# Spreading the pieces of a key stream over the units of a projection and into the attention behind it

## The chip, the cores and the metric

One core of a Trainium2 chip runs the whole program. The metric is the device time of one launch in microseconds (us), the median of three runs.

## The reference, cut to what matters

One layer of a decoder runs for a prompt of 1024 tokens and for 8 samples of 4 new tokens each. What the change touches is the first third of it:

```
z = rms_norm(x) @ w_in            # 2560 columns: q | k | v | a | gate
u = a * sigmoid(gate); c = causal_dwconv(u, 31 taps) ; layer_norm; silu
prompt:  dilated sliding-window attention over its own k, v
sample:  the same over [cached k, v (2048 rows) ; new k, v]; of the 2048 cached
         rows only 384 old (dilation 16) and 512 near ones can be seen
mk, mv = rms_norm(mem) @ w_mk, w_mv
```

Output projection, cross-attention and a gated feed-forward follow and are not touched. All data are float32; a product is computed as three matmuls of rounded high and low parts.

## The kernel before

**Units.** The weights are streamed as units of 128 output columns (512 KB) into a ring of `SLOTS` = 4 buffers at `RING`. `weight(u)` on the SyncE queue (SP) waits until unit u-4 has been multiplied and issues the load of unit u. ScalarE rounds it (`whi`, L698), VectorE makes the rest (`wlo`, L1914), TensorE multiplies (L1311). Units 0 to 7 are w_mk. In units 8 to 23 the eight gate and a units of w_in alternate with the eight of w_mv. Units 24 to 27 are k, 28 to 31 v, 32 to 35 q. `LAST_IN` is 35, and `XFIRST` = 36 is the first unit of w_out.

**Convolution.** Between its `wlo` instructions VectorE works off a fixed list of 124 taps (L1901 and L2007, 128x1024 each): 9 behind each gate or a unit from unit 10 on, 6 behind each k, v and q unit. The taps of a channel tile need the a unit of it. `low_to` is always some units ahead: at w_in unit u before 24 it first makes `wlo` up to u+3, so that the taps stand behind the arrival of unit u+3's weights. When the last tap is done, the mean over channels goes to TensorE between the chunks of q unit 33, and the normalisation follows.

**Key stream.** The cached keys of the samples have to be turned for TensorE. That is done in `PIECES` = 32 pieces (4 for each of 8 batches) in three stages, each two-buffered:

- `turn_keys(p)`, L510 and L511: two DMA transposes of 16-bit halves into `HALVES`. It waits until `part_keys(p-2)` has landed.
- `part_keys(p)`, L520: four DMAs from `HALVES` to `PLANES`. It waits for the turn of p and for the join of p-2.
- The join of p on GpSimd (POOL, L679): two copies from `PLANES` to `WORDS`, once the parting of p has landed.
- `keep_keys(p)`, L526: one DMA stores `WORDS` to `keys_turned` in HBM. It waits for the join of p.

`key_stream(p)` issues turn p, part p-1, keep p-2, in this order. `PIECES_AT` says how many such steps follow on the load of a unit: one in units 8 to 23, sixteen in units 24 to 33; what is left is drained behind unit 34. Then come the loads of the mask tables `wt` and `ws`.

**Windows.** `window(n)` loads a batch's turned keys (`cached_t`, 1792 KB) or cached values (`cached`) into one of three buffers at `PLACES`. The order is keys of batches 0 to 3, values of 0 to 3, then the other four. SP issues windows 0 and 1 when unit 35 is multiplied and window 2 after the last use of the convolution's sums; behind it stand the stores of V and of the convolution state (L579 to L585), and behind these window 3. The attention on TensorE is a written-out order of 64 prompt steps with the samples' key products at fixed places in it: TensorE stops at a key product whose window is missing. Of the last three buffers' places, the one at 160064 is also where `HALVES` and `PLANES` lie.

Of the kernel before, what the change touches and what calls it, by code (L numbers as in the profile page):

```python
# [9 lines left out]
U16 = mybir.dt.uint16  # L10
# [3 lines left out]
P = 128  # L14
D = 1024
NT = D // P
# [27 lines left out]
KEYS = OLD + NEAR  # L44
# [61 lines left out]
class Signals:  # L106
# [14 lines left out]
    def mark(self, name, key, by=1):  # L121
        n = SHARED.get(name, name)
        self.now[n] = self.now.get(n, 0) + by
        assert (name, key) not in self.noted, (name, key)
        self.noted[name, key] = self.now[n]
        return self.sem(name), by
# [5 lines left out]
def layout(nc, ctx, A, O, counts):  # L132
    S = Signals(nc, ctx, counts)
    mark, at = S.mark, S.reached
# [3 lines left out]
    def place(name, off, shape, dt=F32):  # L138
        return nc_at(name, shape, dt, offset=base + off)
# [37 lines left out]
    RING = TAB + 8704  # L177
    SLOTS = 4
# [3 lines left out]
    wt = place("wt", TAB, [P, SEQ])  # L182
    ws = place("ws", TAB + 4096, [P, SBW])
# [4 lines left out]
    def mn(name, off, shape, dt=F32):  # L188
        return place(name, MAIN + off, shape, dt)
# [19 lines left out]
    stage_f = mn("stage_f", 146656, [P, 3, P])  # L209


    PLACES = (47104, 160064, 119808)
    cached = [mn(f"cached{i}", o, [P, KTILES, AW]) for i, o in enumerate(PLACES)]
    cached_t = [mn(f"cached_t{i}", o, [P, AT, KEYS]) for i, o in enumerate(PLACES)]
    HALVES = [mn(f"HALVES{i}", 160064 + 3584 * i, [P, 2, KEYS], U16) for i in range(2)]
    PLANES = [mn(f"PLANES{i}", 160064 + 7168 + 3584 * i, [P, 2, KEYS], U16) for i in range(2)]
    WORDS = [place(f"WORDS{i}", TAB + 3584 * i, [P, KEYS]) for i in range(2)]
    ATT = mn("ATT", 20480, [P, AT, NTOK])
    Pp = [mn("Pp0", 0, [P, 2, SEQ]), mn("Pp1", 8192, [P, 2, SEQ]), place("Pp2", RING + 8192 * (SLOTS - 1), [P, 2, SEQ])]
    PT = mn("PT", 38912, [P, 2, SEQ])  # L220
# [97 lines left out]
    XFIRST = unit_of[XU[0]]  # L318
# [9 lines left out]
    LAST_IN = unit_of["q", AT - 1]  # L328
# [39 lines left out]
        return n, n % len(cached)  # L368

    PIECES = AT * BD  # L370
    PIECES_AT = {u: 1 for u in range(NT, 3 * NT)}
    PIECES_AT.update({3 * NT + i: n for i, n in enumerate((2, 1, 2, 2, 1, 2, 1, 2, 2, 1))})

    def batch_slot(r):

# [87 lines left out]
    def _(sp):  # L463
        def load(dst, src, name, key=0):
            sp.dma_start(dst, src).then_inc(*mark(name, key, 16))  # L465

        def weight(u):
            if u >= SLOTS:
                sp.wait_ge(*at("unit", u - SLOTS))
            w, nk = units[u]  # L470
            load(raw[u % SLOTS][:, 0:nk, :], w, f"raw{u % SLOTS}", u)
# [7 lines left out]
        def window(n):  # L479

            kind, b = ORDER_W[n]
            dst, name = cached[n % len(cached)], f"cached{n % len(cached)}"
            if kind == "k":
                for k in range(2, AT):
                    sp.wait_ge(*at(f"kept{k % 2}", AT * b + k))
                load(cached_t[n % len(cached)][:, :, :], A["keys_turned"][b], name, (n, OLD // P - 1))
                return
            rows = A["cache_win_v"][0, b].rearrange("s h d -> s (h d)")
            load(dst[:, OLD // P:, :], rows[WB - NEAR:WB, :].rearrange("(a p) n -> p a n", p=P), name, (n, "near"))
            for a in range(OLD // P):  # L490
                load(dst[:, a, :], rows.rearrange("(g r) n -> g r n", r=16)[a * 32:(a + 1) * 32, 0:4, :], name, (n, a))
# [21 lines left out]
        def part_keys(p):  # L513

            sp.wait_ge(*at(f"turned{p % 2}", (p, "old")))
            if p >= 2:
                sp.wait_ge(*at("joined", (p - 2, 1)))
            for e in range(2):
                for h in range(2):
                    sp.dma_start(PLANES[p % 2][DH * e:DH * e + DH, h, :], HALVES[p % 2][h:P:2, e, :]).then_inc(*mark(f"planes{p % 2}", (p, e, h), 16))  # L520

        def keep_keys(p):

            b, k = divmod(p, AT)
            sp.wait_ge(*at("joined", (p, 1)))
            sp.dma_start(A["keys_turned"][b, :, k, :], WORDS[p % 2][:, :]).then_inc(*mark(f"kept{p % 2}", p, 16))  # L526

        def key_stream(p):

            if p < PIECES:  # L530
                turn_keys(p)
            if 0 <= p - 1 < PIECES:
                part_keys(p - 1)
            if 0 <= p - 2 < PIECES:
                keep_keys(p - 2)

        load(ident[:, :], A["identity"], "ident")
        for i in range(MT):
# [4 lines left out]
                load_x(i)  # L543
            weight(g + 1)
        p = 0
        for u in range(SLOTS, XFIRST + SLOTS - 1):
            weight(u)
            if SLOTS <= u < SLOTS + BD:
                gather_old(u - SLOTS)
            for _ in range(PIECES_AT.get(u, 0)):  # L550
                key_stream(p)
                p += 1
            if u == XFIRST - 2:
                for p in range(p, PIECES + 2):
                    key_stream(p)
            if u == XFIRST - 1:
                for i in range(2):
                    sp.wait_ge(*at(f"kept{i}", PIECES - 2 + i))
                load(wt[:, :], A["prompt_bias"], "tables", "p")
                load(ws[:, :], A["sample_bias"], "tables", "s")  # L560
            if u == SLOTS + 1:
                load(stage_p[0:KW * CT, 1, :], A["conv_w"].rearrange("a t (k p) -> (a t k) p", p=P), "states", "cw")
                load(stage_p[0:3 * FT, 2, :], A["ffn_conv_w"].rearrange("a t (k p) -> (a t k) p", p=P), "states", "fw")
                ffn_rows = A["state_ffn_conv"].rearrange("a b t (k p) -> (a b t k) p", p=P)
                for i in range(3):
                    n = min(P, 16 * FT - i * P)
                    load(stage_f[0:n, i, :], ffn_rows[i * P:i * P + n, :], "states", ("f", i))
                for i in range(2):
                    load(stage_u[:, i, :], A["state_conv"].rearrange("a b t c -> (a b t) c")[i * 120:(i + 1) * 120, :], "states", ("u", i))

        sp.wait_ge(*at("unit", LAST_IN))
        window(0)
        window(1)
        sp.wait_ge(*at("csq_used", 2 * CH - 1))
        sp.wait_ge(*at("cn", (CONV_ORDER[CH - 1], CT - 1)))
        window(2)
        sp.wait_ge(*at("ztok", ("v", AT - 1, 2)))
        for t in range(TT):
            sp.dma_start(O["win_v_p"][0, 0, t * P:(t + 1) * P].rearrange("s h d -> s (h d)"), V[:, t, :]).then_inc(*mark("v_out", t, 16))  # L579
# [6 lines left out]
        for n in range(len(cached), 2 * BD):  # L586
            kind, b = ORDER_W[n - len(cached)]
# [27 lines left out]
        for t in range(NX):  # L615
# [28 lines left out]
            n = t - MEMK0 - 1  # L644
# [3 lines left out]
            n = t - MEMK0 - 17  # L648
# [3 lines left out]
            n = 2 * (t - MEMV0 - 4) + 4  # L652
# [10 lines left out]
    @block.gpsimd  # L663
    def _(pool):
        pool.memset(ones_d[:, :], 1.0 / D).then_inc(*mark("const", "od"))
        pool.memset(ones_c[:, :], 1.0 / CC).then_inc(*mark("const", "oc"))
        pool.memset(eps[:, :], EPS).then_inc(*mark("const", "eps"))
        pool.memset(carry[:, :, :], 0.0).then_inc(*mark("const", "carry"))
        pool.memset(ssx[:, :, :], 1.0).then_inc(*mark("const", "all"))
        pool.wait_ge(*at("h1t", (2, NT - 1)))  # L670
        pool.memset(U[:, :, 0:PAD], 0.0).then_inc(*mark("pads", 0))
        def join_keys(p):

            pool.wait_ge(*at(f"planes{p % 2}", (p, 1, 1)))
            if p >= 2:
                pool.wait_ge(*at(f"kept{p % 2}", p - 2))
            words = WORDS[p % 2][:, :].bitcast(U16).rearrange("p (n h) -> p h n", h=2)
            for h in range(2):
                pool.tensor_copy(words[:, h, :], PLANES[p % 2][:, h, :]).then_inc(*mark("joined", (p, h)))  # L679

        for p in range(PIECES):
            join_keys(p)
        pool.wait_ge(*at("unit", LAST_IN))
        pool.memset(QW[:, :, :], 0.0).then_inc(*mark("qzw0", 0))
        pool.memset(QO[:, :, :, :], 0.0).then_inc(*mark("qzw0", 1))
# [3 lines left out]
    def _(act):  # L689
# [200 lines left out]
        def mix_attended(c, m):  # L890
            act.activation(op_hi[SLOT["mix", c]][:, m, :], ATT[:, m, c * CW:(c + 1) * CW], ACT.Copy, scale=g_of("g_out_attn", m)).then_inc(*mark("op_hi", ("mix", c, m)))

        def att_square(j, k):
            c, n = CONV_ORDER[j], j * AT + k
            if n >= 4:
                act.wait_ge(*at("asq_used", n - 4))
            act.activation(SQA[n % 4][:, :], ATT[:, k, c * CW:(c + 1) * CW], ACT.Square).then_inc(*mark("asq", n))

# [1000 lines left out]
    def _(dve):  # L1899
# [224 lines left out]
        def sample(g, r):  # L2124
# [23 lines left out]
            if r == GROUP + 15:  # L2148
                dve.wait_ge(*at("sot", g))
                for b in range(4):  # L2150
                    v = bank[5][:, b * P:(b + 1) * P].rearrange("p (k y) -> p k y", y=32)
                    cols = slice(SEQ + (4 * g + b) * TD, SEQ + (4 * g + b + 1) * TD)
                    for e in range(2):
                        rows = slice(64 * e, 64 * e + 64)
                        dve.tensor_copy(ATT[rows, :, cols], v[rows, :, 8 * b + 4 * e:8 * b + 4 * e + 4]).then_inc(*mark("satt", (g, b, e)))

# [29 lines left out]
        def attended(s):  # L2186
            i, hp = STEPS[s]
            dve.wait_ge(*at("pv", s))
            dve.tensor_copy(ATT[:, hp, i * P:(i + 1) * P], bank[4][:, 0:P]).then_inc(*mark("att", s))

# [352 lines left out]
```

## Time and profile before

| | |
|---|---|
| median of 3 runs | 1786.0 us (1782.61 to 1787.22) |
| the profiled execution: its own time | 1790.85 us |
| its span on the core | 1789.0 us |
| mean granted TensorE clock | 0.982 of full speed |
| TensorE matmul busy | 1695.5 us (95%) |
| VectorE busy | 1149.4 us (64%) |
| ScalarE busy | 859.5 us (48%) |
| GpSimd busy | 113.9 us (6%) |

The shares are means over stages with different limits. Until about 386 us the input projection runs, until about 560 us the attention, and then the three long products. Where VectorE, SP or a DMA sets the pace can only be read from the stage itself. Times in rows are from the start of the span.

### The profile page before, as it was taken

Reading aid. Unit: us, or ns where it says so; the run is one execution under the profiler, and the core shown is the slowest. Engines: PE = TensorE matmul, PEld = TensorE weight load, DVE = VectorE, ACT = ScalarE, POOL = GpSimd, SP = SyncE. Lnnn points to the kernel's source line nnn. Section 1 sums busy time; section 2 is a strip of 40 time slices with the busy share of each in tenths; the row PEclk is TensorE's granted clock in tenths of the full one; section 3 lists DMA queues with packets and bytes.
Section 4 is the critical chain, followed back from the end, with each engine's and each line's share of the span. In section 5 each row is a group of like instructions: output and inputs, shape, how many; then the busy total and the mean of one; then the engine's idle time right before and its main releaser. Section 6 shows DMA issues by size and latency. Waiting matters only on the chain.

```text
span 1789.0 us, 29561 instructions
## 1 busy us (share of the span) xinstructions
PE 1695.5 (95%) x11614; PEld 1582.2 (88%) x11614; DVE 1149.4 (64%) x2050; ACT 859.5 (48%) x1616; POOL 113.9 (6%) x76
## 2 busy tenths in 40 slices
PE   7989858998999999999998999999999999999998
PEld 6988858875567999988778989999999999999998
DVE  5399998876775787434467567654576533676633
ACT  7312022374666766655456455443545533655433
POOL 0244443100000000000000000000000000000000
PEclk9999979999999999999999899999999999999999
DMA  9999999449423545544444334444445544444543
GB/s 316 255 242 225 210 221 237 119 157 340 166 84 106 163 148 165 165 123 125 144 128 118 95 107 132 139 131 141 134 138 153 148 133 141 132 139 145 149 134 102
DMA packets 417824, 284.02 MB, mean 159 GB/s; under 512 B 69675, under 2 KB 392353, under 8 KB 415887
## 3 DMA queue, kind: packets, MB, share of 16 engines
q1 hardware_dynamic: 412840, 273.31, 53.8%
q10 hardware_dynamic: 4847, 8.83, 1.5%
q8 instruction: 93, 1.52, 0.4%
q14 instruction: 44, 0.36, 0.1%
HBM read 226.97 MB, written 32.48 MB: 145 GB/s over the span
## 4 chain that ended last, share of the span: by engine, by line
PE 68%; SPq 10%; DMA 8%; DVE 8%; ACT 4%; issue 3%; DVEq 0%; ACTq 0%
PE bank L1311 64%; DMA PLANES<-HALVES 6%; PE bank L1308 4%; SPq L520 3%; SPq L511 2%; SPq L510 2%; DVE C L1901 1%; ACT whi L698 1%; SPq L465 1%; DVE wlo L1914 1%; DVE cv L1901 1%; DMA cached_t<-keys_turned 0%; DMA raw<-in_w_mk_dram 0%; DVE Pp L1905 0%; DVE Y L1901 0%
## 5 line engine op out<-in xcount | busy, mean ns | idle before, releaser
L1914 DVE TENSOR_TENSOR wlo<-raw,whi 128x1024 fp32r<-128x1024 f32 (+1 forms) x312 | 378.7, 1216 | 264.1 <-ACT whi L698 263.8
L1311 PE MATMUL bank<-op_hi,whi 128*128 128x352 f32 x1632 | 541.0, 331 | 4.9 <-DVE wlo L1914 2.8
L1311 PE MATMUL bank<-op_hi,wlo 128*128 128x352 f32 x1632 | 526.8, 323 | 0.0
L1311 PE MATMUL bank<-op_lo,whi 128*128 128x352 f32 x1632 | 525.8, 322 | 0.0
L698 ACT ACTIVATE whi<-raw 128x1024 fp32r<-128x1024 f32 (+1 forms) x312 | 325.3, 1043 | 407.5 <-DMA raw<-in_w_in_dram 149.7
L1311 PEld LDWEIGHTS bank<-op_hi,whi 128*128 128x128 f32 x1632 | 308.5, 189 | 14.7 <-issue 10.0
L1311 PEld LDWEIGHTS bank<-op_lo,whi 128*128 128x128 f32 x1632 | 309.8, 190 | 0.6
L1311 PEld LDWEIGHTS bank<-op_hi,wlo 128*128 128x128 f32 x1632 | 308.1, 189 | 0.0
L1901 DVE SCALAR_TENSOR_TENSOR C<-U,cw,C 128x1024 f32<-128x1024 f32 x120 | 185.9, 1549 | 3.7
L1311 PE MATMUL bank<-h1hi,whi 128*128 128x352 f32 x480 | 161.5, 336 | 15.8 <-DVE wlo L1914 15.8
L1311 PE MATMUL bank<-fhi,whi 128*128 128x352 f32 x528 | 171.1, 324 | 0.0
L1311 PE MATMUL bank<-fhi,wlo 128*128 128x352 f32 x528 | 170.8, 323 | 0.0
L1311 PE MATMUL bank<-h1hi,wlo 128*128 128x352 f32 x480 | 157.5, 328 | 0.0
L1311 PE MATMUL bank<-h1lo,whi 128*128 128x352 f32 x480 | 157.3, 328 | 0.0
L679 POOL COPY WORDS<-PLANES 128x896 uint16<-128x896 uint16 x64 | 111.8, 1790 | 157.1 <-DMA PLANES<-HALVES 157.1
L1311 PEld LDWEIGHTS bank<-h1hi,whi 128*128 128x128 f32 x480 | 93.0, 194 | 17.8 <-issue 17.1
L1311 PEld LDWEIGHTS bank<-fhi,wlo 128*128 128x128 f32 x528 | 99.8, 189 | 0.0
L1311 PEld LDWEIGHTS bank<-fhi,whi 128*128 128x128 f32 x528 | 99.3, 188 | 0.0
L1311 PEld LDWEIGHTS bank<-h1lo,whi 128*128 128x128 f32 x480 | 93.2, 194 | 0.6
L1311 PEld LDWEIGHTS bank<-h1hi,wlo 128*128 128x128 f32 x480 | 92.7, 193 | 0.0
L1311 PE MATMUL bank<-flo_a,whi 128*128 128x352 f32 x264 | 84.9, 322 | 0.0
L1901 DVE SCALAR_TENSOR_TENSOR cv<-aext,fw,cv 128x352 f32<-128x352 f32 (+2 forms) x176 | 81.0, 491 | 3.9
(284 smaller groups left out, 2234.3 us busy)
## 6 DMA issues: line engine op xcount, KB each, us to landing
raw<-in_w_up_dram SPq DMA_DIRECT2D x132, 512.0 KB, 3.8
raw<-in_w_down_dram SPq DMA_DIRECT2D x48, 512.0 KB, 4.0
PLANES<-HALVES SPq DMA_DIRECT2D x128, 112.0 KB, 3.5
keys_turned<-WORDS SPq DMA_DIRECT2D x32, 448.0 KB, 3.8
cached_t<-keys_turned SPq DMA_DIRECT2D x8, 1792.0 KB, 9.9
raw<-in_w_out_dram SPq DMA_DIRECT2D x24, 512.0 KB, 4.1
raw<-in_w_xq_dram SPq DMA_DIRECT2D x24, 512.0 KB, 4.1
raw<-in_w_xo_dram SPq DMA_DIRECT2D x24, 512.0 KB, 4.1
```

Of the source, the lines that this page charges most:

```text
L465: sp.dma_start(dst, src).then_inc(*mark(name, key, 16))
L510: sp.dma_start_transpose(t[:, :, OLD:KEYS], near).then_inc(*mark(name, (p, "near"), 16))
L511: sp.dma_start_transpose(t[:, :, 0:OLD], A["keys_old"][b].bitcast(U16)[:, cols]).then_inc(*mark(name, (p, "old"), 16))
L520: sp.dma_start(PLANES[p % 2][DH * e:DH * e + DH, h, :], HALVES[p % 2][h:P:2, e, :]).then_inc(*mark(f"planes{p % 2}", (p, e, h), 16))
L679: pool.tensor_copy(words[:, h, :], PLANES[p % 2][:, h, :]).then_inc(*mark("joined", (p, h)))
L698: act.activation(whi[v % SLOTS][:, 0:nk, :], raw[v % SLOTS][:, 0:nk, :], ACT.Copy).then_inc(*mark("w_hi", v))
L1308: return pe.transpose(out, in_, ident[r:r + n, r:r + n])
L1311: return pe.matmul(out, lhsT, rhs, start=first, stop=last, skip_group_check=shared)
L1901: return dve.scalar_tensor_tensor(out=out, in0=in0, scalar=scalar, in1=in1, op0=op0, op1=op1)
L1914: dve.tensor_tensor(wlo[v % SLOTS][:, 0:nk, :], raw[v % SLOTS][:, 0:nk, :], whi[v % SLOTS][:, 0:nk, :].bitcast(F32), ALU.subtract).then_in ...
```

## The change

The first two stages are issued in the opposite order (keep p-2, part p-1, turn p). Fewer steps stand beside the units: 25 in units 8 to 35, at most one in each, none in 11, 17 and 21. Five more steps follow on the load of unit 35, then the tables and a sixth; window 0 follows when unit 35 is multiplied, then three last steps, and only behind them windows 1 and 2. The place at 160064 becomes window 2's. The last four pieces are joined in `WORDS2` and `WORDS3`, which lie in the ring's slots 0 and 1, after units 32 and 33 are multiplied. The loads of units 36 to 38 move behind window 2 and the last stores of the stream.

```diff
-    PLACES = (47104, 160064, 119808)
+    PLACES = (47104, 119808, 160064)
...
+    WORDS += [place("WORDS2", RING, [P, KEYS]), place("WORDS3", RING + 5504, [P, KEYS])]
...
-    PIECES_AT = {u: 1 for u in range(NT, 3 * NT)}
-    PIECES_AT.update({3 * NT + i: n for i, n in enumerate((2, 1, 2, 2, 1, 2, 1, 2, 2, 1))})
+    LATE = PIECES - 4
+    PIECES_AT = {u: 1 for u in (*range(NT, 3 * NT, 2), 9, 13, 15, 19, 23, *range(3 * NT, XFIRST))}
+
+    def words_of(p):
+        return WORDS[p % 2 + (2 if p >= LATE else 0)]
...
         def key_stream(p):
 
+            if 0 <= p - 2 < PIECES:
+                keep_keys(p - 2)
+            if 0 <= p - 1 < PIECES:
+                part_keys(p - 1)
             if p < PIECES:
                 turn_keys(p)
-            if 0 <= p - 1 < PIECES:
-                part_keys(p - 1)
-            if 0 <= p - 2 < PIECES:
-                keep_keys(p - 2)
...
-        for u in range(SLOTS, XFIRST + SLOTS - 1):
+        for u in range(SLOTS, XFIRST):
...
-            if u == XFIRST - 2:
-                for p in range(p, PIECES + 2):
-                    key_stream(p)
-            if u == XFIRST - 1:
-                for i in range(2):
-                    sp.wait_ge(*at(f"kept{i}", PIECES - 2 + i))
-                load(wt[:, :], A["prompt_bias"], "tables", "p")
-                load(ws[:, :], A["sample_bias"], "tables", "s")
...
+        while p < LATE + 2:
+            key_stream(p)
+            p += 1
+        for i in range(2):
+            sp.wait_ge(*at(f"kept{i}", LATE - 2 + i))
+        load(wt[:, :], A["prompt_bias"], "tables", "p")
+        load(ws[:, :], A["sample_bias"], "tables", "s")
+        key_stream(LATE + 2)
         sp.wait_ge(*at("unit", LAST_IN))
         window(0)
-        window(1)
+        for p in range(LATE + 3, PIECES + 2):
+            key_stream(p)
         sp.wait_ge(*at("csq_used", 2 * CH - 1))
         sp.wait_ge(*at("cn", (CONV_ORDER[CH - 1], CT - 1)))
+        window(1)
+        sp.wait_ge(*at("joined", (PIECES - 1, 1)))
         window(2)
+        for u in range(XFIRST, XFIRST + SLOTS - 1):
+            for i in range(2):
+                sp.wait_ge(*at(f"kept{i}", PIECES - 2 + i))
+            weight(u)
...
+            if p in (LATE, LATE + 1):
+                pool.wait_ge(*at("unit", LAST_IN - 3 + p % 2))
```

## Rows read from the trace of the kernel before

**Rows 1.** Chain of waits, around 85 us: start, us, what held it.

```profile
80.93 1.28 SPq L511
84.16 3.12 DMA PLANES<-HALVES
87.30 1.25 SPq L510
```

**Rows 2.** Timeline of SP's queue, one step: start us, us, what is issued.

```profile
82.31 2.45 SPq L520 DMA_DIRECT2D PLANES<-HALVES  x4
84.80 0.59 SPq L526 DMA_DIRECT2D keys_turned<-WORDS  x1
85.45 0.45 SPq L465 DMA_DIRECT2D raw<-in_w_mv_dram  x1
```

**Rows 3.** Busy time by stretch: us, PE, PEld, DVE, ACT, POOL (instructions), clock, DMA, GB/s.

```profile
94.00:219.00 125.00, 109.15 (x690) 107.87 (x689) 121.11 (x92) 20.96 (x39) 56.09 (x30) 0.96 1.02 227
235.00:245.00 10.00, 1.78 (x7) 1.78 (x8) 9.82 (x7) 3.36 (x7) 3.41 (x2) 0.50 1.01 286
...
219.00:347.00 128.00, 102.48 (x630) 99.80 (x630) 117.91 (x84) 30.69 (x63) 46.34 (x26) 0.91 0.85 210
347.00:386.00 39.00, 36.62 (x214) 34.19 (x213) 29.89 (x52) 23.93 (x48) 0.07 (x1) 1.00 0.10 28
```

**Rows 4.** VectorE: taps by line (ns min/median/max), groups, 60 to 390 us, and timeline.

```profile
L1901 DVE SCALAR_TENSOR_TENSOR C<-U,cw,C x120: 1269/1285/2235, 96.0 to 345.9; 128x1024 f32<-128x1024 f32 x120
...
L1901 DVE SCALAR_TENSOR_TENSOR C<-U,cw,C 128x1024 f32<-128x1024 f32 x120 | 185.9, 1549 | 3.7
L1914 DVE TENSOR_TENSOR wlo<-raw,whi 128x1024 fp32r<-128x1024 f32 x27 | 37.1, 1393 | 24.5 <-ACT whi L698 24.5
...
92.51 1.23 DVE L1914 TENSOR_TENSOR wlo<-raw,whi 128x1024 fp32r<-128x1024 f32 x1 [8.04 <-ACT whi L698]
...
315.56 1.23 DVE L1914 TENSOR_TENSOR wlo<-raw,whi 128x1024 fp32r<-128x1024 f32 x1 [7.99 <-ACT whi L698]
...
337.98 9.21 DVE L1901 SCALAR_TENSOR_TENSOR C<-U,cw,C 128x1024 f32<-128x1024 f32 x7
```

**Rows 5.** Timeline of GpSimd: joins; 28 run from the second row to the third.

```profile
87.34 2.33 POOL L679 COPY WORDS<-PLANES 128x896 uint16<-128x896 uint16 x2 [5.32 <-DMA PLANES<-HALVES]
96.53 3.92 POOL L679 COPY WORDS<-PLANES 128x896 uint16<-128x896 uint16 x2 [6.86 <-DMA PLANES<-HALVES]
...
324.93 4.38 POOL L679 COPY WORDS<-PLANES 128x896 uint16<-128x896 uint16 x2 [1.12 <-DMA PLANES<-HALVES]
```

**Rows 6.** Timeline of TensorE: units 8 and 10, and unit 26 behind a stop.

```profile
60.15 0.43 PE L1311 MATMUL bank<-h1hi,whi 128*128 128x352 f32 x1
...
71.55 0.33 PE L1311 MATMUL bank<-h1hi,wlo 128*128 128x352 f32 x1
...
87.40 0.32 PE L1311 MATMUL bank<-h1hi,wlo 128*128 128x352 f32 x1
...
243.22 0.39 PE L1308 MATMUL bank<-ident,KT 128*32 128x128 f32 x1 [14.04 <-ACT KS L764]
...
256.56 0.33 PE L1311 MATMUL bank<-h1hi,wlo 128*128 128x352 f32 x1
```

**Rows 7.** Timeline of SP's queue where the attention begins.

```profile
385.90 5.10 SPq L465 DMA_DIRECT2D cached_t<-keys_turned  x3
391.05 5.85 SPq L579 DMA_DIRECT2D out_dram<-V  x8
...
407.68 0.36 SPq L465 DMA_DIRECT2D cached_t<-keys_turned  x1
```

**Rows 8.** Timeline of TensorE: the key product of batch 3.

```profile
416.57 3.21 PE L1311 MATMUL bank<-cached_t,QW 128*32 128x512 f32 x16 [4.62 <-DMA cached_t<-keys_turned]
```

**Rows 9.** DMA issues by line: count, KB each, median us to landing.

```profile
PLANES<-HALVES SPq DMA_DIRECT2D x128, 112.0 KB, 3.5
...
out_dram<-V SPq DMA_DIRECT2D x8, 256.0 KB, 12.4
```

More of the change, by code:

```diff
@@ L525, in keep_keys @@
             sp.wait_ge(*at("joined", (p, 1)))
-            sp.dma_start(A["keys_turned"][b, :, k, :], WORDS[p % 2][:, :]).then_inc(*mark(f"kept{p % 2}", p, 16))
+            sp.dma_start(A["keys_turned"][b, :, k, :], words_of(p)[:, :]).then_inc(*mark(f"kept{p % 2}", p, 16))
         def key_stream(p):
+            if 0 <= p - 2 < PIECES:
+                keep_keys(p - 2)
+            if 0 <= p - 1 < PIECES:
+                part_keys(p - 1)
             if p < PIECES:
                 turn_keys(p)
-            if 0 <= p - 1 < PIECES:
-                part_keys(p - 1)
-            if 0 <= p - 2 < PIECES:
-                keep_keys(p - 2)
         load(ident[:, :], A["identity"], "ident")
@@ L676, in join_keys @@
                 pool.wait_ge(*at(f"kept{p % 2}", p - 2))
-            words = WORDS[p % 2][:, :].bitcast(U16).rearrange("p (n h) -> p h n", h=2)
+            if p in (LATE, LATE + 1):
+                pool.wait_ge(*at("unit", LAST_IN - 3 + p % 2))
+            words = words_of(p)[:, :].bitcast(U16).rearrange("p (n h) -> p h n", h=2)
             for h in range(2):
```

## The prediction

> **What bounds the kernel now.** I read the chain of waits first, then each engine's timeline between 40 and 420 us; the change touches nothing behind that, unless it shifts it. From about 48 to 303 us the chain repeats one pattern [rows 1]: turn p (1.24 + 1.28 us of issue) waits until the parting of p-2 has landed, 3.12 us after its last issue here. The 28 joins that follow such partings start at 96.53 to 324.93 us [rows 5], 8.5 us apart on average. A step holds SP's queue for 2.5 + 2.45 + 0.59 us, and a weight for 0.45 [rows 1, 2]. The weights stand in the same queue, so a weight comes when the stream lets it.
>
> Who suffers is read by stretch. From 94 to 219 us VectorE is busy 121.1 of 125 us and from 219 to 347 us 117.9 of 128 [rows 3]: the taps are nearly the limit by themselves. VectorE idles on a late weight for 8.04 us before the first tap and for 7.99 us late among them [rows 4]. A quieter loss is inside the busy time. A tap takes 1285 ns in the median but up to 2235, and the long ones fall on joins. A join's pair of copies takes 2.33 us when VectorE stands and 3.9 to 4.4 us beside taps [rows 5]. The 120 taps sum to 185.9 us (mean 1549 ns), 31.7 us over 120 times the median; the 27 `wlo` of this time average 1393 ns where the undisturbed one takes 1.23 us, another 4.4 us [rows 4]. That is 36.1 us on 28 joins, **1.3 us a join**.
>
> The last tap ends at 347.2 us [rows 4]. From there TensorE has most of q units 33 to 35 left with the means between them, is busy 36.6 of 39 us at full clock [rows 3], and unit 35 ends when windows 0 and 1 are issued, at 385.9 [rows 7]. So 38.7 us lie between last tap and attention. In the attention TensorE stands 4.62 us for window 3: that was issued at 407.68, 21.8 us after window 0, behind the stores of V, and its product began at 416.57 [rows 7, 8]. Hence what moves the end is when the queue reaches window 3, not when the attention starts.
>
> **Part 1, the input stage.** The gain at the last tap has three terms.
>
> (a) The first tap. Unit 11 carries no step, so SP is free for unit 12 at about 66 us and takes it when unit 8 is multiplied, at 71.9 [rows 6]. Unit 13 follows one step later, at about 78 us, where it was 85.45 [rows 2]. The taps then start when unit 10 is multiplied, 87.7 [rows 6], instead of behind the `wlo` that ends at 93.7 [rows 4]: **-6.0**.
>
> (b) Idle. The later wait is 8.0 us [rows 4]. In the new order SP reaches keep p-2 first and waits for its join. Back to back, part issue to last of four 1.85, landing 3.5, join 2.3 to 4.0, keep 0.6 [rows 2, 5, 9] make 8.3 to 10 us a step, 9.8 beside taps, against 8.5 before. Followed through, weight 15 lands about 2 us and weight 17 about 2 to 5 us after VectorE wants them. From unit 18 on there is slack: later pairs have one step or need 15 us of taps, and in units 24 to 35 one step stands beside 12 to 13.5 us of work. I take 4.5 us of idle left: **-3.5** (bounds -8 and +5).
>
> (c) Joins. When unit 35 is issued 23 pieces have been joined; the queue then drains at 9 to 10 us a piece while the taps have some 30 us to go, so three more. Three of these 26 fall before the first tap: 23 joins against 28, 5 x 1.3 = **-6.5**.
>
> Sum -16.0, last tap near 331. TensorE is not in the way: a unit takes 11.7 us [rows 6] plus 1.4 of turning rows, so unit 31 is done near 298 and unit 33's first chunk near 316. But it then stands some 15 us for the mean. Behind the 14.04 us stop at 243.2 a unit took 13.6 us instead of 11.7 [rows 6], with the granted clock down at half, 1.2 GHz, from 235 to 245 us [rows 3]: **+1.9**. The attention could begin at 385.9 - 14.1 = 371.8.
>
> **Part 2, what is put between.** The tables are issued after step 29, near 298 + 53 = 351 us and land before 360: hidden by the q units. The waits of `WORDS2` and `WORDS3` are for units 32 and 33, done 20 us before: nothing. Step 30 ends near 359, so SP then stands for unit 35, and three steps remain. They are on the path, because windows 1, 2, the V stores and window 3 are behind them. From unit 35's end: window 0 0.4; keep 29 0.6; part 30 1.85 to its last issue; landing; join 2.35; keep 30 0.6; part 31 1.85; landing 3.5; join 2.35; keep 31 0.6 [rows 2, 5, 7, 9]. The first landing is the unknown, since part 30 is issued right behind a window of 1792 KB. By the nearest rows it is 3.5 us, or 12.4 as for the V stores behind three windows [rows 9]. One window is a third of that: 3.5 + 8.9/3 = 6.5. Sum **20.6**, bounds 17.6 and 26.5.
>
> The Trainium skill (DMA: Bandwidth & Descriptors, Queues, rings and completion order) says that descriptors of one ring are consumed in ring order on each DMA engine. By that part 30 waits out the whole window, 8.9 us from issue to product [rows 7, 8], and the sum is near 21; if small transfers slipped past it, it would be 17.6. The 12.4 us of the V stores speak for the ring.
>
> From there to window 3 little differs. Before, the V stores began 5.15 us after window 0 [rows 7]; now window 1 goes first, then keep 31 must land (3.5 us from issue as a parting does, 2.9 left) before three weight loads of 0.45, so they begin at +4.3: **-0.9**. The products of windows 1 and 2 come well before window 3's, and the prompt steps between fit too. TensorE stands there longer, but at the same steps.
>
> **Sum.** -16.0 + 1.9 + 20.6 - 0.9 = +5.6 us at window 3's product. Behind it both kernels do the same. Two joins fall into the attention, at most 2 x 1.3 us of VectorE while TensorE stands for windows anyway: nothing. The DMA engines, at 0.85 to 1.02 of their time now [rows 3], will be less full and land weights and partings sooner; for that I take 0.6 off: +5, so 1790.85 + 5 in the profiled execution (span 1794), and **1791 us** against the median of 1786, which lies 4.9 us under the profiled one.
>
> **Rivals.**
> 1. *The balance tips to faster.* No weight is late, and partings land in 3.5 us even behind the window: -6 - 8 - 6.5 + 1.9 + 17.6 - 0.9 = -1.9. If joins also meet VectorE in its gaps, which a 2.33 us join shows to be possible [rows 5], another 3 to 7 us: 1777 to 1781. Against it: VectorE is busy 95% of the time with taps that no order of SP shortens. It decides once the gain at the last tap exceeds 25 us.
> 2. *The new order holds weights back.* Keep first makes each step wait out its join in front of the next weight. If a step costs 11 us beside taps, weights 13 to 23 are late one after the other, the idle stays at 8 us and the first tap gains 3: -3 - 6.5 + 1.9 + 20.6 - 0.9 = +12.1, 1798. For it: joins of 4.4 us [rows 5]; against it: three units carry no step. It decides at steps above 10.3 us.
> 3. *Nothing visible:* gain and drain cancel within a microsecond or two, 1786. That is the lower half of my own case.
>
> **How the numbers follow.** 0.3% is 5.4 us, about what a measurement here can tell from no change. My case (0.55, 1784 to 1797) lies around the upper edge: 0.36 within, 0.19 above. Rival 1 0.22, nearly all faster; rival 2 0.19, slower; 0.04 elsewhere. Faster 0.21, within 0.40, slower 0.39. The range 1778 to 1802 takes in the bounds of the drain and most of both rivals.
>
> **What the profile after would show.** Last tap near 331 and unit 35's end near 372; window 0 issued then, windows 1 and 2 some 20 us later, near 392; TensorE idle over 10 us before the second key product and 5 to 10 us before the fourth, which begins near 422; from there the same distance to the end. The prediction is wrong if the tables arrive after 372, if window 1 is issued less than 16 us after window 0, or if the last tap ends before 322 or after 340.

## The result, and the profile after

The change made the kernel slower: 1799.12 us median (1795.88 to 1804.52) against 1786.0, ratio 1.0078 with a 95% interval of 1.0057 to 1.0100: a small loss, but clear of the noise. The profiled execution took 1799.32 us, its span is 1797.5 us.

Busy time by stretch of the changed kernel, as in [rows 3]:

```profile
94.00:219.00 125.00, 111.90 (x724) 110.79 (x724) 119.29 (x91) 26.39 (x51) 44.75 (x24) 0.97 0.77 206
219.00:347.00 128.00, 113.55 (x680) 109.09 (x679) 122.76 (x106) 31.76 (x66) 40.42 (x22) 0.93 0.72 172
347.00:386.00 39.00, 22.16 (x133) 20.58 (x131) 18.85 (x23) 21.19 (x39) 9.55 (x8) 0.83 0.74 201
```

Up to 347 us TensorE does more than before (724 and 680 matmuls where it did 690 and 630); from 347 to 386 it does much less, 133 against 214. Over the three stretches it is the same work (1537 and 1534), done earlier: the gain of the input stage is there. It is given back directly behind, where TensorE stands.

VectorE of the changed kernel, groups and timeline, as in [rows 4]:

```profile
L1914 DVE SCALAR_TENSOR_TENSOR C<-U,cw,C 128x1024 f32<-128x1024 f32 x120 | 177.6, 1480 | 3.7
L1927 DVE TENSOR_TENSOR wlo<-raw,whi 128x1024 fp32r<-128x1024 f32 x26 | 37.9, 1471 | 11.6 <-ACT whi L711 11.6
...
89.10 12.86 DVE L1914 SCALAR_TENSOR_TENSOR C<-U,cw,C 128x1024 f32<-128x1024 f32 x8
...
316.41 10.68 DVE L1914 SCALAR_TENSOR_TENSOR C<-U,cw,C 128x1024 f32<-128x1024 f32 x7
...
392.56 0.19 DVE L2132 COPY QW<-QT 64x64 f32<-64x64 f32 x1 [24.22 <-POOL QO L698]
```

The taps (the first 8 of them stand in the third row) start at 89.1 instead of about 96 us and end at 327.1 instead of 347.2 [rows 4]. The last row is what I had not seen: VectorE stands 24.22 us for a memset (an instruction that fills a buffer with one value, here zero) on GpSimd.

GpSimd (three rows) and then the queue of SP and TensorE at the attention, as in [rows 5], [rows 7] and [rows 8]:

```profile
381.64 2.27 POOL L692 COPY WORDS<-PLANES 128x896 uint16<-128x896 uint16 x2 [14.61 <-DMA PLANES<-HALVES]
389.10 2.27 POOL L692 COPY WORDS<-PLANES 128x896 uint16<-128x896 uint16 x2 [5.19 <-DMA PLANES<-HALVES]
391.28 1.00 POOL L697 MEMSET QW<- 128x1088 f32 x1
...
369.67 0.34 SPq L469 DMA_DIRECT2D cached_t<-keys_turned  x1
370.05 0.43 SPq L530 DMA_DIRECT2D keys_turned<-WORDS  x1
370.58 2.44 SPq L524 DMA_DIRECT2D PLANES<-HALVES  x4
...
391.39 0.33 SPq L530 DMA_DIRECT2D keys_turned<-WORDS  x1
396.42 1.06 SPq L469 DMA_DIRECT2D cached_t<-keys_turned  x2
397.61 10.26 SPq L469 DMA_DIRECT2D raw<-in_w_out_dram  x3
407.92 6.94 SPq L590 DMA_DIRECT2D out_dram<-V  x8
...
420.21 0.36 SPq L469 DMA_DIRECT2D cached_t<-keys_turned  x1
...
393.33 0.34 PE L1324 MATMUL bank<-KT,QO 128*32 128x32 f32 x8 [22.68 <-DVE QO L2134]
...
428.59 3.21 PE L1324 MATMUL bank<-cached_t,QW 128*32 128x512 f32 x16 [9.76 <-DMA cached_t<-keys_turned]
```

Unit 35 is done and window 0 issued at 369.67, the stream's last store follows at 391.39, windows 1 and 2 at 396.42, window 3 at 420.21. Its product begins at 428.59, 12.0 us later than before [rows 8]. From there to the end of the span it is 1368.9 us; in the profiles of the experiments below 1365.8 to 1371.6, in that of the kernel before 1372.4. So the place of this one product tells the time of an execution to within some 7 us. The profiled execution of the kernel before took 4.9 us more than its median, so the two profiles are only 8.5 us apart where the medians are 13.1.

### The profile page after: what moved, and what is told of

Its sections match the earlier page's. It is cut to its first block, busy times and chain, and to the rows that moved or that the text cites. A ratio compares the mean times of both kernels' runs of the same rounds, so it can differ in the third digit from the quotient of the medians.

```text
span 1797.5 us, 29564 instructions
## 1 busy us (share of the span) xinstructions
PE 1693.1 (94%) x11614; PEld 1578.5 (88%) x11614; DVE 1148.2 (64%) x2050; ACT 860.0 (48%) x1616; POOL 109.5 (6%) x76
## 4 chain that ended last, share of the span: by engine, by line
PE 67%; issue 15%; POOL 6%; DVE 5%; ACT 3%; SPq 2%; DMA 1%; POOLq 0%; DVEq 0%; ACTq 0%
PE bank L1324 63%; POOL WORDS L692 6%; PE bank L1321 4%; SPq L469 1%; ACT whi L711 1%; DVE cv L1914 1%; DVE wlo L1927 1%; DMA raw<-in_w_mk_dram 0%; DMA cached_t<-keys_turned 0%; DVE Y L1914 0%; DVE Pp L1918 0%; SPq L590 0%; ACT wide L725 0%; DVE op_lo L1914 0%; DVE XT L2299 0%
## 5 line engine op out<-in xcount | busy, mean ns | idle before, releaser
L1914 DVE SCALAR_TENSOR_TENSOR C<-U,cw,C 128x1024 f32<-128x1024 f32 x120 | 177.6, 1480 | 3.7
L692 POOL COPY WORDS<-PLANES 128x896 uint16<-128x896 uint16 x64 | 107.5, 1723 | 223.7 <-DMA PLANES<-HALVES 223.7
L1324 PEld LDWEIGHTS bank<-h1hi,whi 128*128 128x128 f32 x480 | 92.6, 193 | 13.7 <-issue 13.1
```

Of the source, the lines that this page charges most:

```text
L1324: return pe.matmul(out, lhsT, rhs, start=first, stop=last, skip_group_check=shared)
L1914: return dve.scalar_tensor_tensor(out=out, in0=in0, scalar=scalar, in1=in1, op0=op0, op1=op1)
```

## The experiments

Each ratio is to the kernel before, timed beside that run; its median was 1784.4 us beside the first four runs below, 1784.8 beside the next four and 1782.3 and 1783.0 beside the last ones. So compare ratios, where the runs stand in different groups. The changed kernel itself stands at 1.0078.

**memset_early.** The two memsets were the last thing in GpSimd's program; now they stand in front of the last two joins.

```diff
         for p in range(PIECES):
+            if p == PIECES - 2:
+                pool.wait_ge(*at("unit", LAST_IN))
+                pool.memset(QW[:, :, :], 0.0).then_inc(*mark("qzw0", 0))
+                pool.memset(QO[:, :, :, :], 0.0).then_inc(*mark("qzw0", 1))
             join_keys(p)
-        pool.wait_ge(*at("unit", LAST_IN))
-        pool.memset(QW[:, :, :], 0.0).then_inc(*mark("qzw0", 0))
-        pool.memset(QO[:, :, :, :], 0.0).then_inc(*mark("qzw0", 1))
```

> The changed kernel, with the two GpSimd memsets of QW and QO taken from behind the last two joins to in front of them (behind unit 35). Theory A (window 3 is the gate; the memsets cost only because the convolution's last square sum stands behind them on VectorE and holds window 1 back from 391.7 to 396.4 us): attention starts near 372 us, window 1 is issued at 392, window 3's product begins near 424 instead of 428.6, time 4 to 5 us less, about 1794.5. Theory B (the late start of the attention at 392 us is itself what the change costs): 12 us or more are won, 1787 or less. Theory C (neither, the queue behind window 1 takes the time whatever comes before): 1799.

Measured: 1794.17 us, ratio 1.0053 (1.0034 to 1.0072). Its timelines of SP and TensorE:

```profile
387.63 0.32 SPq L530 DMA_DIRECT2D keys_turned<-WORDS  x1
388.13 1.06 SPq L469 DMA_DIRECT2D cached_t<-keys_turned  x2
...
395.83 3.21 PE L1325 MATMUL bank<-cached_t,QW 128*32 128x512 f32 x16 [12.26 <-DMA cached_t<-keys_turned]
...
420.74 3.21 PE L1325 MATMUL bank<-cached_t,QW 128*32 128x512 f32 x16 [8.87 <-DMA cached_t<-keys_turned]
```

Window 1 now follows the last store after 0.5 us, not 5.03. VectorE goes on at 368.3, 24 us earlier than in the changed kernel, and only about 5 us of that reach the end, since TensorE then stands 12.26 us for window 1 and 8.87 for window 3. Window 3's product is 7.9 us earlier, 3.0 of them because unit 35 ended at 366.66 in this execution, 4.5 because of the memsets. The intervals of 1.0053 and 1.0078 overlap, so the times alone do not show the gain; the 4.5 us at window 1 do. Theory A holds and B falls: the late start of the attention is not what costs.

**old_order.** The order turn, part, keep put back in `key_stream`, the spreading kept.

> The changed kernel with the order inside a step put back (turn, part, keep), the spreading kept. Theory A (keep first makes a step wait out its join): steps back to back take 8.5 us instead of 9.5 to 10 beside taps, weights come earlier between 80 and 200 us, the last tap ends 0 to 4 us earlier, the three last steps take 19 instead of 22 us: about 1795. Rival (the new order is what spares VectorE or the weights): last tap later than 330 us and a time above 1802.

Measured: 1796.25 us, 1.0071 (1.0052 to 1.009): not told apart from the changed kernel. Its last tap ends, at the latest, when the first sum over channels starts, and the attention waits as long:

```profile
328.20 0.53 DVE L2097 TENSOR_TENSOR CSUM<-C 128x352 f32<-128x352 f32 x1
...
391.33 0.19 DVE L2132 COPY QW<-QT 64x64 f32<-64x64 f32 x1 [22.38 <-POOL QO L698]
```

The 19 to 20 us at the last tap come from the rest of the change, the spreading; the order within a step adds about 1 us at most to them once the steps are spread. The rival, a last tap later than 330 us, is out; theory A's earlier last tap did not come either.

**before_reversed.** The opposite: the kernel before with only the new order inside a step.

> The kernel before with only the order inside a step reversed (keep, part, turn). Theory A (a step then includes its join: 9.8 instead of 8.5 us beside taps, and the stream sets the pace of the weights): 30 steps take 25 to 40 us longer, the last tap ends near 375 to 385 us and the time is 1810 to 1825. Rival (steps are hidden beside taps and products anyway): within 5 us of 1786.

Measured: 1809.1 us, 1.0147 (1.0122 to 1.0171). The `wlo` group and the first sum over channels of its VectorE:

```profile
L1914 DVE TENSOR_TENSOR wlo<-raw,whi 128x1024 fp32r<-128x1024 f32 x27 | 34.5, 1288 | 50.1 <-ACT whi L698 50.1
...
369.26 0.52 DVE L2084 TENSOR_TENSOR CSUM<-C 128x352 f32<-128x352 f32 x1
```

Where one or two steps stand behind nearly every weight, the new order costs: VectorE idles 50.1 us on late weights instead of 24.5 [rows 4], the last tap comes 22 us later. The sign is theory A's and the size just under its lower edge.

**drain_first.** The changed kernel with the last three steps in front of window 0.

```diff
-        key_stream(LATE + 2)
+        for p in range(LATE + 2, PIECES + 2):
+            key_stream(p)
         sp.wait_ge(*at("unit", LAST_IN))
         window(0)
-        for p in range(LATE + 3, PIECES + 2):
-            key_stream(p)
```

> The changed kernel with the last three steps of the key stream in front of the wait for unit 35 and window 0, nothing else moved. Theory A (the end of the stream and what stands behind it set window 3): the stream no longer stands for unit 35 nor shares with window 0, its last store is issued near 384 instead of 391.4 us, windows 0 to 2 come at 384 to 390, window 3's product near 421, time about 1791.5. Rival (window 0's early issue is what keeps the attention going): window 0 comes 15 us later and the time rises above 1799.

Measured: 1785.2 us, 1.0008 (0.9994 to 1.0022). One edit takes back the whole loss. Its SP and TensorE:

```profile
362.69 2.40 SPq L524 DMA_DIRECT2D PLANES<-HALVES  x4
...
377.60 0.33 SPq L530 DMA_DIRECT2D keys_turned<-WORDS  x1
378.04 5.65 SPq L469 DMA_DIRECT2D cached_t<-keys_turned  x3
383.82 11.09 SPq L469 DMA_DIRECT2D raw<-in_w_out_dram  x3
...
406.78 0.36 SPq L469 DMA_DIRECT2D cached_t<-keys_turned  x1
...
415.17 3.21 PE L1323 MATMUL bank<-cached_t,QW 128*32 128x512 f32 x16 [11.38 <-DMA cached_t<-keys_turned]
```

The last store comes at 377.6 instead of 391.4, 13.8 us earlier where I expected 7.4: SP no longer stands for unit 35 before it parts piece 30 (362.69 instead of 370.58), and that parting has no window in front of it. Window 0 is issued 8.4 us later than in the changed kernel, and the first key product waits only 0.83 us for it (385.54). The edit moves several things at once: with the joins the memsets come earlier too (377.49 instead of 391.28), so the 13.4 us at window 3's issue are not the price of the stream alone.

**weights_late.** The changed kernel with the loads of units 36 to 38 behind window 7.

> The changed kernel, with the loads of units 36 to 38 taken from in front of the V stores to behind window 7, where SP issues them about 40 us later and long before their use. Theory A (these three loads stand on the path to window 3: 10.26 us of issue behind two windows, where my sum had 1.35): from window 1's issue to window 3's 18 to 20 us instead of 23.8, window 3's product near 424, time 4 to 5 us less, about 1794.5. Rival (the queue is full of windows anyway and only hands the wait on to the V stores, which then take 16 us as before): nothing won, 1798 to 1800.

Measured: 1794.1 us, 1.005 (1.0032 to 1.0069). SP's queue:

```profile
396.41 1.06 SPq L469 DMA_DIRECT2D cached_t<-keys_turned  x2
397.52 6.04 SPq L586 DMA_DIRECT2D out_dram<-V  x8
...
412.33 0.38 SPq L469 DMA_DIRECT2D cached_t<-keys_turned  x1
```

From window 1 to window 3 15.9 us instead of 23.8, and 6.8 us earlier at window 3's product (421.82). The first of the three loads is not used before 525 us; they cost about 5 us by standing in front of one that is waited for. Here too the intervals (1.005 and 1.0078) overlap, and the 7.9 us between windows 1 and 3 are the evidence. Theory A holds.

**before_late_stores.** The kernel before, with the V and convolution-state stores behind window 3.

> The kernel before, with the stores of V and of the convolution state behind window 3 instead of in front of it. Theory A (in the kernel before too the queue in front of window 3 sets the attention): TensorE no longer stands 4.62 us for window 3, its product starts near 412, time 3 to 5 us less, about 1781. Rival (DMA throughput is the limit, and stores behind window 3 delay the value windows by as much): 1784 to 1787.

Measured: 1779.98 us, 0.9972 (0.996 to 0.9984). TensorE of this run:

```profile
412.47 1.71 PE L1312 MATMUL bank<-cached_t,QW 128*32 128x512 f32 x16
```

The product of window 3 waits for nothing. The kernel before had the same gate, and 5 us to be had there, as theory A said.

**drain_weights and drain_weights_stores.** The moved drain with late weights, and with late stores as well.

> The run with the drain moved (last three steps in front of window 0), with the loads of units 36 to 38 behind window 7 as well. Theory A: from window 0 to window 3 21 to 23 us instead of 28.7, window 3's product near 409 instead of 415.2, time 6 us less than that run's 1785.2, about 1779. Rival (the queue hands the wait on to the V stores): 1784 to 1786.

> The changed kernel with all three moves: the last three steps of the stream in front of window 0, the loads of units 36 to 38 behind window 7, the V and state stores behind window 3. Theory A (window 3's issue is the gate): with it gone, the 15 us won by the input stage arrive; window 3 is issued at about 390 us, its product begins near 402 to 404 where the run with only the drain moved had 415.2, time 1773 to 1776. Rival (DMA throughput behind 378 us is the limit): the value windows are late instead, 1780 to 1784.

Measured: 1779.46 us, 0.9972 (0.9957 to 0.9987), and 1775.59 us, 0.9939 (0.9917 to 0.9961). Window 3's product begins at 410.57, where 409 was expected, and in the second run at 406.67, where I had 402 to 404:

```profile
406.67 1.71 PE L1325 MATMUL bank<-cached_t,QW 128*32 128x512 f32 x16
```

In the second no window beyond the first is waited for, and both times are theory A's. But the input stage's gain does not arrive in full. The fair comparison is before_late_stores, where no window beyond the first is waited for either: its product begins at 412.47, 5.8 us later, and its ratio is 0.9972. The kernel of drain_weights_stores stands at 0.9939 here and at 0.9971 in pair_a below. So of 20 us at the last tap some 6 at most are left, and by the longer measurement nothing can be told apart. What holds the rest back is again the end of the stream: its last store is issued at 380.69 and window 0 at 381.13, only 5.2 us earlier than in before_late_stores, and TensorE stands 7.5 us for the memsets behind the last join.

**memset_and_windows**, and **pair_a** and **pair_b**. The last kernel again, with the memsets in front of the last join and windows 0 and 1 in front of the stream's last store; and then both kernels side by side.

> The run with all three moves (drain, weights, stores; 0.9939 of before), with the two memsets taken in front of the last join and with windows 0 and 1 issued before the last store of the stream instead of behind it. Theory A (what is left in front of the attention is 7.5 us of TensorE standing for the memsets behind the stream, then window 0): attention starts near 371 to 374 us, window 0 is issued near 375 instead of 381.1, window 3's product begins near 402 instead of 406.7, time 4 to 6 us less, about 1771. Rival (the last parting and join now share the DMA engines with two windows, so that the last store and window 2 slip by as much): 1774 to 1777.

> The kernel of drain_weights_stores again, now on the same chip and in the same rounds as the next one: ratio near 0.994 if its first measurement holds.

> The kernel of memset_and_windows again, beside the one before it. Its profile has window 3's product 9.6 us earlier than drain_weights_stores has, while the two ratios (0.9954 and 0.9939) overlap. Theory A (the product of window 3 tells the end, the two were timed on different chips): 4 to 9 us faster than the run beside it. Rival (the profiled execution was a lucky one): within 3 us of it.

Measured: 1773.35 us, 0.9954 (0.9941 to 0.9968); side by side 0.9971 (0.9957 to 0.9984) without and 0.9946 (0.993 to 0.9962) with the step, 1775.17 and 1772.41 us. By the profiles window 3's product begins at 397.12 in the first run, but at 403.76 and 403.04 in the pair, so much of the first profile's lead was luck. memset_and_windows lies between theory A's 1771 and the rival's 1774. In the pair the medians are 2.8 us apart and the ratios 0.25%, or 4.5 us, with intervals that overlap by 0.0005: between the rival's 3 us and theory A's 4 to 9 it stays undecided. pair_a also says that the 0.9939 of the same kernel was flattering. About 0.995 of the kernel before is the best version found.

## Why the prediction was right, term by term

The forecast, 1791 and rather slower than faster, has the right sign, and 1799 lies inside the range 1778 to 1802, but near its upper end, and outside the 1784 to 1797 of my own case. The mechanism was my own case's: the input stage wins, the end of the stream gives it back, and window 3's product hands the difference on. A loss beyond 0.3% had a chance of 0.39, no visible change had 0.40, and the number is nearest to rival 2's 1798, whose mechanism the runs refute. That 1799 stayed in the range is luck: the terms behind the last tap came out 10.5 us worse than forecast, and a last tap 4.1 us better than forecast hid a part of that. The terms at that product, forecast and measured:

| term | forecast | measured | from |
|---|---|---|---|
| last tap | -16.0 | -20.1 | 327.1 against 347.2 |
| last tap to unit 35 | +1.9 | +3.9 | 42.6 against 38.7 |
| window 0 to the end of the last store's issue | +20.6 | +22.0 | 369.67 to 391.72 |
| from there to window 1 | 0 | +4.7 | 391.72 to 396.42 |
| window 1 to window 3, against window 0 to window 3 | -0.9 | +2.0 | 23.8 against 21.8 |
| issue to product | 0 | -0.5 | 8.4 against 8.9 |
| sum | +5.6 | +12.0 | 428.59 against 416.57 |

*Last tap.* Too small by 4.1. The joins cost what I said: 22 of them beside taps, not 23, and (177.6 - 120 x 1.285) + 26 x (1.471 - 1.23) = 29.7 us, 1.35 a join; that is 6.4 us less than before, where I had 6.5. The taps start 6.9 us earlier (forecast 6.0). The idle behind the first tap was the mis-sized term: it fell by 6.2 us, where I had 3.5. VectorE waited 1.07 and 2.64 us for weights 15 and 17, 3.7 in all against 4.5 taken, and the kernel before had idled 9.9 us there, not 8.0: besides the 7.99 it stood 1.94 us for the `wlo` at 201.72, which I had overlooked. About 0.6 us are left over.

*Last tap to unit 35.* I counted the slow clock behind TensorE's stop for the mean. The stop was 7.37 us instead of some 15, and the slow clock was there: 0.50 of full speed, 1.2 GHz, from 328 to 334 us and 0.64 from 334 to 336, where the kernel before had 1.00 from 325 to 345. By these rows it cost at most about 3 us, an estimate. From 347 to unit 35's end the clock was 1.00 again; the 0.83 of the stretch to 386 comes from the stop for the memsets behind it. The joins of this time also slow the normalisation on VectorE, which I had left out: five of them stand there, where the kernel before had none. The two were not separated.

*The stream behind window 0.* Part 30 was the unknown. It was issued from 370.58 and joined from 381.64, 11.06 us, where the same parting without a window in front took 4.86 (362.69 to 367.55 in drain_first). I had taken 8.3 of the 11; the steps around it took 1.3 us less than I had. The Trainium skill's rule of ring order (DMA: Bandwidth & Descriptors, Queues, rings and completion order) agrees with the late landing; it would have given about 21 for the term, against 22.0 measured. No run issues the window from another queue, so whether the order of the ring or a mere sharing of the DMA engines makes the parting late is not shown.

*To window 1.* Of the steps of the prediction this is the one that was missing. I let window 1 follow the last store at once, and never followed GpSimd's own list of instructions past the joins. Two memsets stand there. VectorE waits for them before it does the last sum of squares, TensorE's mean waits for that, and SP waits for the mean before window 1. The last joins moved past unit 35 and took the memsets with them. memset_early shows the price, 4.5 us at window 1. The same wait made one forecast of the profile false: I had the attention begin near 372 and TensorE stand over 10 us before the second key product. It stood 22.68 us before the attention, for the memsets, and not at all before that product; the forecast picture appears only in memset_early.

*Window 1 to window 3.* I costed three weight loads at 0.45 us each from a queue with little in it. Behind two windows of 1792 KB their issue took 10.26 us; of that the V stores gave part back (12.3 instead of 16.6 us up to window 3). weights_late shows the price, about 5 us.

Rival 2, that the new order holds weights back, is false for the changed kernel (old_order) and true for the kernel before (before_reversed), although its 1798 is nearer to the measured time than my 1791. Rival 1 needed a gain of 25 us at the last tap; 20.1 came. That window 3 is the gate, on which the whole sum stood, is shown from both sides: by memset_early, where an attention that starts 24 us earlier gains only what window 3's product gains, and by before_late_stores and weights_late, where an earlier window 3 alone shortens the kernel by about 5 us.

## What to carry to other kernels

When work is moved behind a point where another stage starts, follow every in-order queue that it passes through, to the last instruction: here two memsets of 1.3 us together, on an idle engine, cost 4 to 5 us because they stood behind the moved work. A stage that ends earlier gives little or nothing if the next one is paced by what stands in the DMA queue, here 0 to 6 of 20 us even after all repairs; find the transfer whose consumer really stands, and take everything that nobody waits for from in front of it. An order of issue that is free when steps are sparse can cost 20 us when they are dense, so test it in the schedule that it is meant for. And repair the kernel before in the same way before you credit a change with what its repairs brought: late stores alone gave 0.9972 without it.

## What the runs showed of the hardware

- The issue of a DMA takes longer when large ones stand before it in its queue: a 512 KB weight load mostly took 0.45 us of SP's time in the input stage of the kernel before, and 3.2 to 3.7 us behind two windows of 1792 KB (for three of them 10.26 us in the changed kernel, 9.54 in memset_early, 11.07 in old_order), or behind three windows (11.09 in drain_first).
- Small DMAs behind a large one on the same queue land late: from first issue to join 11.06 us behind a window of 1792 KB against 4.86 us without it (drain_first), for the same four 112 KB transfers.
- A join on GpSimd costs VectorE's taps and `wlo` 1.29 us before and 1.35 us after, though the joins start 8.5 us apart there and 11 us here (an average: busy time over that of the median tap and the undisturbed `wlo`, divided by 28 and 22 joins). The join itself takes 2.6 to 4.8 us beside them instead of 2.3.
